# Four of eight depthwise chunks on TensorE and four on VectorE, in place of five and three

**Trace summary.** One profiled execution on the slowest core, in us unless ns is written; L12 is line 12 of the kernel. 1 busy time (PEld: TensorE's weight loads), 2 busy tenths in 40 slices (PEclk: granted clock), 3 DMA queues, 4 the chain that ended last, 5 costly groups with the idle time before them and its releaser, 6 DMA issues. The chain is left out here.

```text
span 2912.3 us, 41900 instructions
## 1 busy us (share of the span) xinstructions
PE 2208.2 (76%) x14298; PEld 1575.6 (54%) x14298; DVE 1875.5 (64%) x4128; ACT 1247.1 (43%) x3036; POOL 660.0 (23%) x600
## 2 busy tenths in 40 slices
PE   7988855544487667766443445999999999999998
PEld 4533733311175445544210112998759989985798
DVE  1886366667669556966776675667645666575555
ACT  3245233323357435653223333445444454464544
POOL 0420134444434333334444441000000000000000
PEclk9998977765599897888655555999999999999999
DMA  9970699999999999999999997555335545542554
GB/s 307 385 286 1 220 419 419 419 420 420 421 418 404 398 417 418 406 400 410 419 421 421 421 420 296 189 184 167 109 101 185 184 159 187 185 159 73 158 183 149
DMA packets 159308, 855.89 MB, mean 294 GB/s; under 512 B 17712, under 2 KB 17840, under 8 KB 92720
## 3 DMA queue, kind: packets, MB, share of 16 engines
q0 software_dynamic: 85392, 579.38, 48.4%
q1 hardware_dynamic: 72000, 261.73, 26.5%
q10 hardware_dynamic: 1760, 12.75, 1.3%
HBM read 852.73 MB, written 1.05 MB: 293 GB/s over the span
## 5 line engine op out<-in xcount | busy, mean ns | idle before, releaser
L2257 DVE TENSOR_TENSOR w_lo<-weights,w_hi 128x512 fp32r<-128x512 f32 x528 | 364.2, 691 | 281.1 <-ACT w_hi L988 279.1
L910 POOL DMA_INDIRECT arena<-experts,arena x308 | 365.1, 1185 | 650.3 <-PE ps L1862 442.5
L1862 PE MATMUL ps<-arena 128*32 128x512 f32 x1232 | 232.2, 838 | 347.7 <-ACT arena L1192 335.0
L988 ACT ACTIVATE w_hi<-weights 128x512 fp32r<-128x512 f32 x528 | 333.0, 632 | 375.7 <-PE ps L1814 278.9
L2510 DVE SCALAR_TENSOR_TENSOR arena<-arena 128x1024 f32<-128x1024 f32 x308 | 372.7, 1225 | 185.9 <-DMA arena<-experts,arena 180.1
L1812 PE MATMUL ps<-a_hi,w_hi 128*128 128x256 f32 x1408 | 399.8, 284 | 5.9 <-DVEq L2276 2.8
L1813 PE MATMUL ps<-a_lo,w_hi 128*128 128x256 f32 x1408 | 399.1, 283 | 0.0
L1814 PE MATMUL ps<-a_hi,w_lo 128*128 128x256 f32 x1408 | 399.1, 283 | 0.0
L1186 ACT ACTIVATE arena<-arena 128x1 f32<-128x1 f32 x512 | 101.7, 199 | 614.4 <-DVE arena L2510 348.2
L2510 DVE SCALAR_TENSOR_TENSOR held<-held,arena 128x1024 f32<-128x1024 f32 x204 | 247.1, 1223 | 111.9 <-DMA held<-experts,arena 106.3
L1862 PE MATMUL ps<-held,arena 128*32 128x512 f32 x816 | 157.3, 854 | 211.9 <-ACT arena L1192 210.8
(11 more groups left out here) (277 smaller groups left out, 3810.8 us busy)
## 6 DMA issues: line engine op xcount, KB each, us to landing
weights<-stream SPq DMA_DIRECT2D x497, 512.0 KB
arena<-mod_rows_in POOLq DMA_DIRECT2D x69, 512.0 KB, 8.6
mod_rows<-mod_rows_in POOLq DMA_DIRECT2D x11, 512.0 KB, 8.7
arena<-experts,arena POOLq DMA_INDIRECT x308
held<-experts,arena POOLq DMA_INDIRECT x204
arena<-gain_rows ACTq DMA_DIRECT2D x1, 3072.0 KB, 12.5
arena<-rpb_windows ACTq DMA_DIRECT2D x4, 512.0 KB, 13.6
arena<-keys_in ACTq DMA_DIRECT2D x2, 1024.0 KB, 9.3
```

What stands on the lines that cost most here:

```text
L910: pool.indirect_dma_start(out=pair_of(k), out_offset=None, in_=experts[k // PICKS], in_offset=bass.IndirectOffsetOnAxis(ap=expert[:, at:at ...
L988: act.activation(w_hi[:, o % 2, part], weights[:, t.unit, part], ACT.Copy).then_inc(hi_ready, 1)
L1862: ins = pe.matmul(ps[first:first + WAVE, v % 2, :], diag[:, one % DIAGS, :], v_of(one, HALF * half, HALF * (half + 1)), start=(k % WAVE_PI ...
L2257: dve.tensor_tensor(w_lo[:, o % 2, part], weights[:, t.unit, part], w_hi[:, o % 2, part].bitcast(F32), ALU.subtract) \
```

**Timings so far.**

| what | us |
|---|---|
| median of 3 runs | 2917.06 (2916.26 to 2918.3) |
| the profiled execution | 2914.11 |
| its span, first to last instruction | 2912.3 |
| busy: PE, DVE, ACT, POOL | 2208.2, 1875.5, 1247.1, 660.0 |
| moved by DMA | 855.89 MB, mean 294 GB/s |

**Reference program.**

```python
def conformer_conv(h, w_pw1, b_pw1, w_dw, b_dw, g_ln, b_ln, w_pw2, b_pw2):
    d = h.shape[-1]
    a = h @ w_pw1 + b_pw1
    a = a[..., :d] * jax.nn.sigmoid(a[..., d:])
    a = lax.conv_general_dilated(a, w_dw[:, None, :], window_strides=(1,),
                                 padding=[(CONV_WIDTH // 2, CONV_WIDTH // 2)], ...
                                 feature_group_count=d) + b_dw
    a = jax.nn.silu(layer_norm(a, g_ln, b_ln))
    return a @ w_pw2 + b_pw2
```

**Modification.** Chunk 3 moves from TensorE to VectorE. Chunk 4 takes its place at the head of `PW1_ORDER`, since the first tapped chunk must be ready first, and chunk 3 is now the fifth.

```diff
-PW1_ORDER = [3, 0, 1, 2, 4, 5, 6, 7]
-TAPPED = [3, 4, 5, 6, 7]
-DIRECT = [(0, 1, 2)]
+PW1_ORDER = [4, 0, 1, 2, 3, 5, 6, 7]
+TAPPED = [4, 5, 6, 7]
+DIRECT = [(0, 1, 2, 3)]
```

**After the run.** New time over old: 1.0035, so close to no change.

The changed kernel takes 2925.82 us (median of 7 runs, 2922.62 to 2934.28), the kernel before 2916.26 in the same comparison: ratio 1.0035, 95% interval [1.0025, 1.0045], so 10.2 us slower (7.3 to 13.1). The profiled execution takes 2925.82 us with a span of 2924.0, 11.7 more than the span before.

The account below looks back on a forecast made before the run. Up to 1785 us, bytes over 418 GB/s plus DMA's empty time were taken to bound the kernel. Steps summed to 3.9 to 8.5 us a pass, 5.5 taken; two passes add 11 to 2917.06: 2928 us, own range 2923 to 2934, overall 2914 to 2937.

Parts of the forecast that it names:

- the first part: Up to 1785 us DMA bounds the time; the change can only alter DMA's empty time in the two convolution passes.
- Step 1: Beats 177 to 191: 15 more VectorE taps, 4.0 us; waits for pairs absorb 1.8 us, pick 192 is 2.2 us late.
- Step 2: Seven more taps up to pick 199: 4.0 us late, so gather 208 is late and DMA empty 4.0 us longer.
- Step 3: Up to the last tap at beat 207: 15 more taps than at pick 199's place, VectorE 8.0 us late.
- step 5: Closing steps, from pick 208's start at 945.9: gather 222 comes at 972.6 to 975, 6.4 to 9 us later.
- Step 4: The mean: VectorE waits 2 to 4.5 us for TensorE's sum, 3.5 taken, against 4.58 before; one microsecond comes back.
- Step 6: DMA's lack for pick 226 at 980 not incurred again, 2.5 us back; gather 224 may lack up to 2 us.
- I cost this at no gain: Per pass, 31 diagonals off ScalarE and 31 taps off TensorE, about 10 and 9 us, counted as gaining nothing.
- A: The ring of ten pairs absorbs VectorE's lateness: 0 to 2.5 us a pass, 2917 to 2922 us; chance 0.25.
- B: ScalarE and TensorE are the real limit, so faster: 2909 us, at best 2906; chance 0.07.
- C: Lateness meets the choice at beats 209 to 213 with nothing recovered: 2937 to 2941 us; chance 0.07.
- D: POOL's gathers get slower beside VectorE's taps: 4.5 us on top, 2932 us; chance 0.03.

Follow-up runs that it names:

- Experiment 9: The change with SiLU of the spread on ScalarE one beat later, at 213 instead of 212; 2922.65 us, ratio 1.0018 to the kernel before.
- experiment 1: The change with the closing steps (mean, variance, spread, pw2 and on) put back at beat 210; 2915.47 us, ratio 1.0000 to the kernel before.
- 3: The kernel before plus a fourth VectorE tap into an unread scratch tile; five chunks stay on TensorE, closing steps at 210; 2921.74 us, ratio 1.0018.
- Experiment 2: The change with only chunk 3's first tap, its 30 others left out, closing steps at 207; 2918.96 us, ratio 1.0012 to the kernel before.
- 213 with four chunks: The change with the closing steps at beat 213 instead of 207; 2918.02 us, ratio 1.0007 to the kernel before.
- 211 with five: The kernel before, five chunks on TensorE, no tap moved, with the closing steps at beat 211 instead of 210; 2917.40 us, ratio 1.0001.
- 208: The change with the closing steps at beat 208 instead of 207; 2913.58 us, ratio 0.9998 to the kernel before.

**Why the prediction was right, and where it was not.**

The forecast was 2928 us with 2923 to 2934 as its own range; 2925.8 came, by +10.2 us against a sum of 11. Part of that closeness is luck, as the last two points show. DMA's empty time in the passes took it all, as the first part said, though not in equal halves: 386 GB/s in the first for the 394 named, and by the stage rows 9.1 us there and 3.4 us around the second. By steps, each time of the first pass with the 1.6 us added that this execution was ahead:

- **Step 1** (pick 192 2.2 us late, the waits for pairs used up): 896.5, so 1.5 late. Of the four waits none is left ahead of 896.
- **Step 2** (pick 199 and gather 208 4.0 late, 933.6): pick 199 is 3.2 late, the gather at 930.93, 2.9 late. The term was too large by 1.1 us, 0.8 of it VectorE's own lateness.
- **Step 3 and the start of step 5** (pick 208 at 945.9): 943.44, so 0.9 us under the forecast when the start is counted. The beat is the 2.2 us forecast.
- **Step 4** (wait of 3.5, 2 to 4.5): 2.31. TensorE stood idle 3.33 us ahead of the pair and then took 3.58 us for the sum, between the two rows of before and near the lower level's 3.78. The Trainium skill ("TensorE: Matmul & The Clock Gate", The HAM clock gate) says that a clock gate sets the clock by how busy the array has lately been. The trace agrees: the granted clock is 1.00 from 940.5 to 943.3 and 0.55 from 944.45 to 948. So the rate was right here, but the microsecond it would have added did not come: the pair ahead of the sum took 1.12 us and began (943.37) as VectorE's last tap ended, so the wait held no time for its diagonal.
- **Step 5** (gather 222 at 972.6 to 975, 6.4 to 9 later): 972.28, 7.7 later. (The lower bound does not follow from its own terms, 969 + 2 = 971; the measured time, 973.9 with the 1.6 us, is inside by either.) This chain was right in each link: pick 212, SiLU, two tables, pick 213. It was named, and its price was blamed on VectorE's lateness. Experiment 9 shows that the same late VectorE with SiLU behind pick 213 brings gather 222 6.2 us earlier.
- **Step 6 failed.** It had the lack at 980 not incurred again (-2.5 us) and up to 2 us for pick 224. Gather 224 came 13.6 us late and 980 shows 192 GB/s for 279: (279 - 192)/418 x 5 = 1.0 us more lost in that slice instead of 1.7 less. The step saw only that `pw2` ends earlier, not that its first output and the softmax now held pick 215.
- **"I cost this at no gain"**, the relief of ScalarE and TensorE, was wrong too by the runs: about 5 us (experiments 1 and 3). It hid the size of the closing steps' cost, about 10 us (the change against experiment 1, 6 to 14 by the two intervals). A sum of 11 that put it all on load hit the time with a wrong attribution: load +5, relief -5, place of the closing steps +10. These are the differences along one path (before, 3, 1, the change); the terms need not be independent. Experiment 2 gives a second reading: with the load left out and the steps at 207, 3.5 us are left, where -5 and +10 would leave 5, and the load is worth 6.7.

Of the rivals, *A* was refused by 386 GB/s, *B*'s condition (the mean 6.4 us before 951.11) was not met at 948.04, though its claim that ScalarE and TensorE matter behind the taps was sound, and *C* by the time. *D*'s mechanism is in the rows and small. Some gathers issued while VectorE runs pick and taps end to end take 1.89 us for 0.94; their mean from 800 to 1000 rises from 1.12 to 74.82/60 = 1.25 us. At 940 to 945, where they come back to back, DMA moves 352 GB/s: (1 - 352/418) x 5 = 0.8 us. That the slow gathers are the cause of it is not shown; they came every 2.2 us, and DMA takes 2.47 us for a pair. The measure that the prediction gave for *D* (a mean over 1.2) was met without the time that it gave.

**What to carry to other kernels.**

Where one engine frees buffers only for a pair of items, a step of another engine can cost by which side of the pair's last item it stands on, and not by how early it is: first look for the item whose partner is long done. When a change moves work and, through a computed beat, also the steps behind it, time the two apart before trusting a sum; this one was near the truth with terms that were wrong by 5 us and more and cancelled. Nor does a rule drawn from one such place hold at the next: parity alone fails at 213 with four chunks and at 211 with five, so the pairs are to be followed in the trace of each kernel. And an edit of one such beat can be worth more than the division of work that moved it: four and four is 10 us worse at 207 and no worse at 208.

**What was not expected of the hardware.**

The time of an indirect DMA on POOL can double, 0.94 to 1.89 us, where VectorE's instructions follow each other without a gap. In the kernel after, the gathers at 936.99, 939.18, 941.39 and 943.58 are one to a VectorE beat, each with only 0.30 us of idle time ahead; at 945.77, where VectorE waits for the mean, the next takes 0.94 again.

```profile
936.99 1.89 POOL L910 DMA_INDIRECT arena<-experts,arena  x1 [0.30 <-issue]
...
945.77 0.94 POOL L910 DMA_INDIRECT arena<-experts,arena  x1 [0.30 <-issue]
```

It isn't the rule for each gather. Of those of the kernel after from 360 to 1780 us, 112 lie wholly within VectorE's picks, taps and means: 36 take over 1.8 us and 27 under 1.1. Of the 74 that meet none of these, 73 take under 1.1 and none over 1.8. In the kernel before VectorE was busy 5.00 of 5 us from 930 to 935, and POOL still had:

```profile
930.85 1.02 POOL L910 DMA_INDIRECT held<-experts,arena  x1 [0.31 <-issue]
932.85 0.96 POOL L910 DMA_INDIRECT arena<-experts,arena  x1 [0.97 <-PE ps L1862]
```

The Trainium skill ("SBUF — State Buffer", Who interferes with whom) says that a VectorE instruction with two SBUF inputs contends with a GpSimd instruction that reads SBUF. This trace agrees so far as long gathers occur only beside such instructions; what decides which of them become long is not shown. The prediction looked at the mean over a pass, 1.12 us, in which the long ones vanish.
